# Eight weight tensors of a two-layer decoder step laid out on the host in the order in which SBUF holds them

### What is the reference?

```python
def layer(x, c, l, pos0, attention, pool_prev, h0_re, h0_im):
    B, S, _ = x.shape
    mod = jnp.dot(jax.nn.silu(c), w_ada[l]) + b_ada[l]
    sh1, sc1, g1, sh2, sc2, g2 = [m[:, None, :] for m in jnp.split(mod, 6, axis=-1)]
    h = rmsnorm(x, norm1_g[l]) * (1.0 + sc1) + sh1
    proj = h @ w_in[l]
    ...
    u_pool, q, k, v, u_ssm = jnp.split(proj, cuts, axis=-1)
    y_a, pool_new = pool_mix(u_pool, pool_prev, pos0, pool_w[l], pool_scale[l])
    ...
    o = attention(q, k, v, lam, l)
    y_b = (rmsnorm(o, subln_g[l]) * (1.0 - lam_init)).reshape(B, S, ATTN_WIDTH)
    y_c, h_re, h_im = ssm_mix(u_ssm, h0_re, h0_im, ssm_a_re[l], ssm_a_im[l], ssm_log_dt[l],
                              ssm_b_re[l], ssm_b_im[l], ssm_c_re[l], ssm_c_im[l], ssm_d[l],
                              glu_w[l], glu_b[l])
    mix = jnp.concatenate([y_a, y_b, y_c], axis=-1).astype(x.dtype)
    x = x + g1 * (mix @ w_out[l])
    h2 = rmsnorm(x, norm2_g[l]) * (1.0 + sc2) + sh2
    x = x + g2 * moe_ffn(h2, router_w[l], router_bias[l], exp_w_gate[l], exp_w_up[l], exp_w_down[l],
                         shared_w_gate[l], shared_w_up[l], shared_w_down[l])
```

### What does the change do?

Eight weights are rearranged on the host before they are handed to the kernel, so that what one transfer brings to one partition is contiguous in device memory. The pieces become 8 KB (4 KB for the two halves of the first output block, 2 KB for `glu_w` and `router_w`). The bytes, the order of the transfers, the buffers, the waits and all computation stay the same. The host's rearrangement is outside the measured time.

```diff
-        par(gluw[:, :, :], a["glu_w"][layer].rearrange("(k p) n -> p k n", p=P))
-        par(rw[:, :, :], a["router_w"][layer].rearrange("(k p) n -> p k n", p=P))
+        par(gluw[:, :, :].rearrange("p k n -> p (k n)"), a["glu_w"][layer])
+        par(rw[:, :, :].rearrange("p k n -> p (k n)"), a["router_w"][layer])
...
                 if f == 0:
-                    sp.dma_start(seg(wide[:, 0, j]), columns(win, ORDER[2 * j] // 2)).then_inc(wide_loaded[0], 16)
+                    sp.dma_start(wide[:, 0, j], win[0, j]).then_inc(wide_loaded[0], 16)
...
-                    src = win[:, first:first + 512].rearrange("(k p) n -> p k n", p=P)[:, 4 * j:4 * j + 4]
-                    sp.dma_start(half_block(wide[:, f % 2, j]), src).then_inc(wide_loaded[f % 2], 16)
+                    assert first == 256 + 512 * (f - 1)
+                    sp.dma_start(wide[:, f % 2, j], win[f, j]).then_inc(wide_loaded[f % 2], 16)
                 else:
-                    sp.dma_start(half_block(wide[:, f % 2, j]), block_columns(ada, f - WIDE_IN + ADA_RING, j))\
-                        .then_inc(wide_loaded[f % 2], 16)
+                    sp.dma_start(wide[:, f % 2, j], ada[f - WIDE_IN + ADA_RING, j]).then_inc(wide_loaded[f % 2], 16)
 
         def early_ada(layer, q):
             for j in range(2):
-                sp.dma_start(half_block(early_at(layer, q)[:, j]), block_columns(a["w_ada"][layer], q, j)).then_inc(ada_loaded[q].sem, 16)
+                sp.dma_start(early_at(layer, q)[:, j], a["w_ada"][layer, q, j]).then_inc(ada_loaded[q].sem, 16)
...
-                sp.dma_start(half_block(narrow[:, j]), block_columns(a["w_ada"][layer], q, j)).then_inc(narrow_loaded[j], 16)
+                sp.dma_start(narrow[:, j], a["w_ada"][layer, q, j]).then_inc(narrow_loaded[j], 16)
...
-                sp.dma_start(seg(wide[:, WIDE_OUT % 2, 0])[:, 4 * j:4 * j + 4],
-                             columns(wout, 0)[:, 4 * j:4 * j + 4]).then_inc(wide_loaded[WIDE_OUT % 2], 16)
+                sp.dma_start(wide[:, WIDE_OUT % 2, 0, 1024 * j:1024 * j + 1024],
+                             wout[0, :, 1024 * j:1024 * j + 1024]).then_inc(wide_loaded[WIDE_OUT % 2], 16)
...
-                sp.dma_start(seg(narrow[:, f % 2]), columns(wout, f + 1)).then_inc(narrow_loaded[f % 2], 16)
+                sp.dma_start(narrow[:, f % 2], wout[f + 1]).then_inc(narrow_loaded[f % 2], 16)
...
-                sp.dma_start(seg(wide[:, 1, j]), a[name][layer].rearrange("(k p) n -> p k n", p=P)).then_inc(wide_loaded[1], 16)
+                sp.dma_start(wide[:, 1, j], a[name][layer]).then_inc(wide_loaded[1], 16)
...
-            sp.dma_start(narrow[:, 1].rearrange("p (k n) -> p k n", k=2),
-                         a["shared_w_down"][layer].rearrange("(k p) n -> p k n", p=P)).then_inc(narrow_loaded[1], 16)
+            sp.dma_start(narrow[:, 1], a["shared_w_down"][layer]).then_inc(narrow_loaded[1], 16)
...
+def by_partition(w):
+
+    w = np.asarray(w)
+    return w.reshape(DEPTH, w.shape[1] // P, P, w.shape[2]).transpose(0, 2, 1, 3).reshape(DEPTH, P, -1)
...
+def half_blocks(w):
+
+    blocks = column_blocks(w, 512)
+    return blocks.reshape(DEPTH, blocks.shape[1], P, 2, SEG).transpose(0, 1, 3, 2, 4)
...
+LAID = {
+    "w_ada": half_blocks, "w_in": in_blocks, "w_out": lambda w: column_blocks(w, 256),
+    "shared_w_gate": by_partition, "shared_w_up": by_partition, "shared_w_down": by_partition,
+    "glu_w": by_partition, "router_w": by_partition,
+}
...
+    laid = {**inputs, **{name: lay(inputs[name]) for name, lay in LAID.items()}}
```

More of the change, by code:

```diff
@@ L615, in _ @@
     def _(sp):
[L616 to L626, removed]
         def load(sem_, dst, src):
@@ L640, in wide_fill @@
             ada, win = a["w_ada"][layer], a["w_in"][layer]
+            assert ORDER[0] // 2 == IN_SEGS - 1 and ORDER[2] == 0
             wait_wide(layer, f)
@@ L2364, with column_blocks, in_blocks @@
 ]
+def by_partition(w):
+    w = np.asarray(w)
+    return w.reshape(DEPTH, w.shape[1] // P, P, w.shape[2]).transpose(0, 2, 1, 3).reshape(DEPTH, P, -1)
+def column_blocks(w, n):
+    return np.stack([by_partition(w[:, :, n * s:n * s + n]) for s in range(w.shape[2] // n)], axis=1)
+def half_blocks(w):
+    blocks = column_blocks(w, 512)
+    return blocks.reshape(DEPTH, blocks.shape[1], P, 2, SEG).transpose(0, 1, 3, 2, 4)
+def in_blocks(w):
+    first = np.stack([by_partition(w[:, :, IN_W - 256:]), by_partition(w[:, :, 0:256])], axis=1)
+    return np.concatenate([first[:, None], half_blocks(w[:, :, 256:IN_W - 256])], axis=1)
+LAID = {
[3 more added lines that the diff above has]
+}
 def kernel(**inputs):
@@ L2372 @@
     arrays, ins = {}, {}
-    for name, x in [*inputs.items(), ("consts", shape_constants())]:
+    laid = {**inputs, **{name: lay(inputs[name]) for name, lay in LAID.items()}}
+    for name, x in [*laid.items(), ("consts", shape_constants())]:
         x = np.ascontiguousarray(x)
```

### What did one profiled run look like?

The page is one execution under the profiler, slowest core; times in us unless marked ns, Lnnn a source line. Parts: engine busy times, 40 slices in busy tenths (PEclk is TensorE's granted clock), DMA queues, the critical chain, the costliest instruction groups (busy, mean ns, idle before and its releaser), DMA issues.

```text
span 1746.3 us, 28238 instructions
## 1 busy us (share of the span) xinstructions
PE 1623.5 (93%) x10621; PEld 909.3 (52%) x10621; DVE 963.6 (55%) x2406; ACT 239.2 (14%) x607; POOL 501.0 (29%) x563
## 2 busy tenths in 40 slices
PE   7898999999989999999789989999999999899994
PEld 4674675454445444545367647754544544444443
DVE  3886467554445644544469764774454454445445
ACT  3223331000002100000031332300000000000001
POOL 1305004332323333332102250233333333233310
PEclk9997999999999999999979979999999999999997
DMA  9668467999999999999975675599999999999983
GB/s 325 236 243 294 129 262 272 415 389 339 405 409 396 378 409 412 405 391 397 347 271 193 244 268 196 202 367 414 408 409 412 396 400 408 394 386 402 411 322 133
DMA packets 161301, 588.79 MB, mean 337 GB/s; under 512 B 43081, under 2 KB 61213, under 8 KB 107278
## 3 DMA queue, kind: packets, MB, share of 16 engines
q1 hardware_dynamic: 118528, 529.01, 77.3%
q0 software_dynamic: 39584, 57.61, 9.4%
q10 hardware_dynamic: 3054, 0.38, 0.2%
HBM read 775.21 MB, written 56.95 MB: 477 GB/s over the span
## 4 chain that ended last, share of the span: by engine, by line
PE 83%; DVE 9%; issue 3%; DMA 2%; ACT 1%; ACTq 1%; SPq 1%; DVEq 0%; POOLq 0%
PE ps L1455 40%; PE ps L1468 19%; PE ps L1157 4%; PE ps L988 4%; PE ps L1303 3%; PE ps L1044 2%; PE ps L1415 1%; PE ps L1052 1%; PE ps L1021 1%; DMA ypart<-yrows_k 1%; PE ps L1017 1%; SPq L656 1%; ACTq L581 1%; DMA yrows_k<-ytok,idx_y 1%; DVE xTs L2254 1%
## 5 line engine op out<-in xcount | busy, mean ns | idle before, releaser
L1455 PE MATMUL ps<-raw,xTs 128*64 128x256 f32 x4928 | 597.0, 393 | 3.8 <-DVE xTs L2254 3.8
L1455 PEld LDWEIGHTS ps<-raw,xTs 128*64 128x64 f32 x4928 | 333.3, 135 | 213.8 <-issue 5.4
L956 POOL DMA_INDIRECT yrows_k<-ytok,idx_y x192 | 194.2, 1011 | 719.0 <-DVE ytok L2139 666.6
L2254 DVE STREAM_TRANSPOSE xTs<-xg 64x256 f32<-64x256 f32 x768 | 335.4, 437 | 9.3 <-DMA xg<-hrows,idx_x 1.5
L1468 PE MATMUL ps<-dn,scratch 128*64 128x512 f32 x1152 | 275.2, 599 | 23.4 <-issue 21.9
L2139 DVE COPY ytok<-ps 128x512 f32<-128x512 f32 x192 | 132.8, 692 | 241.5 <-PE ps L1468 241.0
L2133 DVE TENSOR_TENSOR scratch<-scratch,ps 128x128 f32<-128x128 f32 x192 | 55.2, 288 | 321.0 <-ACT scratch L1753 320.8
L949 POOL DMA_INDIRECT xg<-hrows,idx_x x192 | 201.7, 1050 | 106.0 <-issue 57.9
L1753 ACT ACTIVATE scratch<-ps 128x128 f32<-128x128 f32 x192 | 53.3, 278 | 1086.3 <-PE ps L1455 1086.3
L1468 PEld LDWEIGHTS ps<-dn,scratch 128*64 128x64 f32 x1152 | 80.7, 136 | 135.3 <-issue 110.8
L1455 PE MATMUL ps<-wide,xTs 128*64 128x256 f32 x1216 | 146.8, 392 | 0.0
(11 more groups left out here) (396 smaller groups left out, 1301.7 us busy)
## 6 DMA issues: line engine op xcount, KB each, us to landing
raw<-in_exp_w_gate SPq DMA_DIRECT2D x154, 1024.0 KB, 10.3
raw<-in_exp_w_up SPq DMA_DIRECT2D x154, 1024.0 KB, 18.1
dn<-in_exp_w_down SPq DMA_DIRECT2D x144, 1024.0 KB, 17.1
narrow<-in_exp_w_down SPq DMA_DIRECT2D x48, 1024.0 KB
wide<-in_exp_w_gate SPq DMA_DIRECT2D x38, 1024.0 KB
wide<-in_exp_w_up SPq DMA_DIRECT2D x38, 1024.0 KB
wide<-in_w_ada SPq DMA_DIRECT2D x20, 1024.0 KB, 10.2
narrow<-in_w_ada SPq DMA_DIRECT2D x18, 1024.0 KB, 8.5
```

Source lines behind the costliest of these rows:

```text
L956: pool.indirect_dma_start(yrows_k.rearrange("t (h d) -> (t h) d", h=2), bass.IndirectOffsetOnAxis(ap=idx_y[:, b:b + 1], axis=0), ytok[n % ...
L1455: ins = mm(ps[64 * h:64 * h + 64, 2 + n % 2, 0:256], xTs[n % 2][:, k, :, :].rearrange("p u i -> p (u i)"), w[:, k, h], start=k == 0, stop= ...
L2254: ins = v.transpose(xTs[n % 2][64 * e:64 * e + 64, :, u, :], xg[n % NX][64 * u:64 * u + 64, 256 * e:256 * e + 256].rearrange("p (k j) -> p ...
```

### How fast was the old version?

| what | value |
|---|---|
| time, median of 3 runs | 1745.41 us (1742.62 to 1747.05) |
| profiled execution | 1748.27 us, span 1746.3 us |
| TensorE matmul busy | 1623.5 us (93%) |
| VectorE busy, ScalarE busy | 963.6 us (55%), 239.2 us (14%) |
| TensorE clock granted, mean | 0.963 |
| DMA | 588.79 MB, mean 337 GB/s, 161301 packets, of which 107278 under 8 KB |
| SyncE's queue (q1) | 118528 packets, 529.01 MB |
| ScalarE's queue (q10) | 3054 packets, 0.38 MB |

### Did it help?

New time over old: 1.0055, so slower.

The changed kernel takes 1756.53 us (median of 6 runs, 1752.37 to 1758.34) against 1745.95 us for the kernel before (6 runs, 1742.62 to 1749.91) in the same measurement: ratio 1.0055, interval 1.0042 to 1.0067. (The ratio is taken over all the runs; the medians alone lie 10.6 us or 0.61% apart.) The profiled execution took 1757.09 us with a span of 1755.2 us, 8.9 us more than the span before.

A forecast was written before the change was run, and what follows sets the result against it. TensorE was taken to set the time over nearly the whole span, its matmuls busy 93%. From 1745.4 us, 9 us lost at the start and 3 us gained at layer one's end gave 1751 us; predicted 1750.8 us, range 1735 to 1757 us.

The forecast's parts named there:

- a small loss: Whole kernel: 1745.4 + 9 - 3 = 1751 us; chance of slower by over 0.3% 0.42, within 0.3% 0.31.
- turns, piece by piece: Start: engines alternate between SyncE's and ScalarE's queues by piece, so with 8 KB pieces each turn takes four times as long.
- The loss at the start: Start: ScalarE stays held until 27 to 30 us, so the silu and the chain behind it start about 9 us later.
- The gain at the end of layer one: Modulation blocks ending layer one: larger pieces on full DMA engines gain 5% over 43 us, about 2 to 3 us.
- two places where the change could act: Layer one's end and the kernel's start, the only places found where a transfer ends a wait on the chain.
- The other side: Start: fewer SyncE pieces free ScalarE at about 10.5 us, gaining 8 to 9 us, to 1734 us; faster by over 0.3%: 0.27.

### Why the forecast of a small loss was right, and what in it was off

**The main cause.** The kernel became 10.6 us slower because the change delays its start by 11.4 us. ScalarE issues 3054 small pieces of parameters on its own queue before it computes the silu that the modulation needs. At the same time SyncE's queue loads 8 MB of modulation weights over the same 16 DMA engines. The engines let as many pieces of the one queue pass as of the other (698 and 698 from 20 to 24 us before, 211 and 209 after), so with 8 KB pieces in place of 2 KB on SyncE's side ScalarE's small ones pass at less than a third of the rate. ScalarE is held in its issues until 30.7 us in place of 19.3 us, and TensorE waits 12.0 us for the silu in place of 1.4 us. With only these 8 MB put back to 2 KB pieces the kernel took 1746.38 us against 1747.46 us for the kernel before, and the silu began at 19.4 us: the loss was gone.

**Turns, not queued bytes.** The forecast read equal rates of the two queues in the kernel before as turns, piece by piece. A rival was that SyncE, no longer held at its queue, has all 8 MB queued by 9 us, so that ScalarE waits behind the bytes. With the 8 KB pieces kept and ScalarE's two largest parameters brought in 512 pieces in place of 2560, SyncE had the 8 MB queued just as early (its last issue began at 8.0 us), the silu began at 10.3 us, and the kernel took 1741.96 us (ratio to the kernel before 0.9968, interval 0.9958 to 0.9979). The Trainium skill, page "DMA: Bandwidth & Descriptors", section "Queues, rings and completion order", says that each engine goes round the queues that have work, packet by packet, and that a packet is typically 9 to 17 descriptors. The trace agrees with the turns, but shows turns of one piece and not of a group: taken record by record, 231 pieces of ScalarE's, of 64 bytes each, began to pass from 24 to 28 us in the changed kernel, and 219 of them were followed within 4 to 8 ns by the start of a piece of SyncE's, where unrelated times would give about 53.

**The loss at the start: right in kind, a little small.** The forecast had the silu 9 us later, at the draining of the 8 MB. It was 11.4 us (30.70 - 19.29). The step that was mis-sized is where ScalarE gets free: not when the 8 MB have nearly drained, 27 to 30 us, but just after that, at 30.7 us, since most of its pieces were still waiting then (1760 of them passed from 28 to 32 us). That nothing behind the silu absorbs the delay held: the first projection matmuls came 11.7 us later (60.25 against 48.53 us), and so did the output projection (214.35 against 202.62 us).

**The gain at the end of layer one: right, at its lower end.** It was put at 2 to 3 us over the 43 us behind the first modulation issue, from full DMA engines that move more with 8 KB pieces. They moved 419 GB/s where it had been 388. From the first modulation issue to the sample sums the two kernels with 2 KB pieces there took 46.3 and 46.0 us, and the three with 8 KB pieces 44.2, 43.6 and 44.1 us: about 2.2 us. Counted from the second expert step the changed kernel gained 2.4 us on the one before, but over that longer stretch the two kernels with the old layout differ from each other by 2.1 us.

**The sum of the profiled spans**: +11.5 us up to the first expert step, -1.6 us in that step, -2.4 us up to the end of layer one and +1.5 us in layer two make, but for rounding, the 8.9 us by which the spans differ. The -1.6 us are not the change's: the same 32 matmuls took 5.46 us in the profile before, where TensorE's clock was granted at 0.50, its lower level of 1.2 GHz, from 275 to 278 us, after TensorE had idled for 2.0 us. They took 3.87 us in all the others, among them a kernel with the old layout; in the changed kernel the clock stayed at 1.00 there after 1.7 us of idling. The +1.5 us are a term that the forecast put at nothing, since it found only two places where the change could act. From the sample sums of layer one to the end the two kernels with the old layout took 860.6 and 861.6 us, and the three with the new one 862.1, 862.6 and 862.4 us. So it looks like a small cost of the new layout, but no run isolates it and its cause stays open.

**What the forecast missed by.** Its sum gave 1751.4 us, 5.1 us under the measured 1756.53 us. The start cost 2.4 us more than said, the end of layer one gave back some 0.6 us less, layer two took 1.5 us that were not in the sum, and the kernel before came out 0.5 us slower in this measurement than in the one that the sum began from.

**The other side was worth far less than said.** The strongest case for a gain was that fewer pieces from SyncE free ScalarE at 10.5 us and save 8 to 9 us. The runs show that a free ScalarE could not have saved that: with the old weights and few pieces on ScalarE's queue the silu did begin at 10.6 us, and the kernel took 1745.25 us, ratio 0.9988. TensorE has start matmuls of its own, which in the kernel before ended at 20.4 us, 1.4 us before the silu's result came, so the silu was 1.4 us from not mattering. In the run with the free ScalarE these matmuls began 1.3 us later and ended at 21.5 us, and the first projection began at 48.74 us against 48.53 us: nothing of the 8.7 us arrived there. (When they begin differs between executions: at 10.1 us in the kernel before, and at 11.0 us in the changed kernel with the old pieces put back at the start.) What the 2.2 us by which this kernel was faster come from is not shown. The forecast had read when the silu begins, but not when TensorE first asks for it; the same step misled the expectation for the changed kernel with 512 pieces on ScalarE's queue, which gained 14.6 us on the changed kernel in place of 19 us.

**The layout itself is good.** With few pieces on ScalarE's queue in both kernels, the new layout took 1741.96 us (1738.91 to 1742.86) and the old 1745.25 us (1741.65 to 1748.71).

### What carries over to other kernels?

When pieces of one DMA queue are made larger, look at who else has small pieces under way on the same engines at that time: they get a turn for each large piece, and an engine that is held in its issues can't compute. Count the turns of the small queue and multiply by the time of a large piece, or cut their number in the same change. And before a gain is written down for an earlier result, read when its consumer first asks for it.

### What did the runs show of the hardware?

- The two hardware queues pass pieces in equal numbers whatever their size, as long as both have work: 702 and 701 in 4 us against pieces of 2 KB, 226 and 228 against pieces of 8 KB, 212 and 213 where the small ones were mostly 512 bytes. A piece of 64 bytes so costs its queue some 0.3 us of an engine beside 8 KB pieces; while the other queue ran dry, 1760 small ones went through in 4 us. The turns are of one piece: 219 of 231 pieces of 64 bytes were followed within 4 to 8 ns by the start of an 8 KB piece.
- An issue is cheap while little is under way on its queue and long behind much, and then it grows with the turns: the same kind of transfer (1024 pieces of 64 bytes) took ScalarE 0.59 us for the first and 11.59 us for the second beside 8 KB pieces, and 3.85 us for the second beside 2 KB pieces. It looks as if the queue were full; how much one takes was not measured. The Trainium skill, page "DMA: Bandwidth & Descriptors", section "Issuing engines are not separate DMA queues", says that transfers started by different engines interleave on the same 16 engines, which the trace bears out, and that the sequencer's time for starting one is usually small beside the transfer. Here it was not: ScalarE spent 22 us, from 8.31 to 30.66 us, in three issues whose last piece began to pass at 33.2 us.
